# Handing x, mem and the norm gains over in turned layout to a two-block transformer kernel

## The edit

x and mem are also passed transposed, and the 12 gains as two arrays with one column to each 128 values. The transposes of x, mem and the gains on TensorE are gone; ScalarE and VectorE split the turned operands from SBUF. The turned x and the first gains are loaded by ScalarE's queue; SyncE's begins with the first weight unit in two halves, and X and the identity follow after the fourth unit. The turned mem is loaded ahead of mem, which is still loaded for its squares. Both stand in space that others use later.

```diff
@@ SyncE, first retention turn
-                        if first and c == 0:
-                            sp.dma_start(*columns(X, x, u)).then_inc(x_in[u], 16)
-                            if u == 0:
-                                sp.dma_start(ident[:, :], identity).then_inc(ident_in, 16)
-                        load(U + (4 * c + u), rows(w_ret, 512 * u, h * NB + D * c))
-                    if first and c == 0:
+                        if first and c == 0 and u == 0:
+                            half = raw[:, 0].rearrange("p a b n -> p (a b) n")
+                            sp.dma_start(half[:, 0:2, :], rows(w_ret, 0, h * NB, k=2)).then_inc(raw_first, 16)
+                            sp.dma_start(half[:, 2:4, :], rows(w_ret, 256, h * NB, k=2)).then_inc(raw_landed[0], 16)
+                        else:
+                            load(U + (4 * c + u), rows(w_ret, 512 * u, h * NB + D * c))
+                    if first and c == 0:
+                        for u in range(4):
                             sp.dma_start(*columns(X, x, u)).then_inc(x_in[u], 16)
+                        sp.dma_start(ident[:, :], identity).then_inc(ident_in, 16)
                         small_tables()
@@ SyncE, ahead of mem
             sp.wait_ge(group_filled, DO_G[3] + 1)
+            sp.dma_start(memT[:, :, :], mem_turned.rearrange("(k p) s -> p k s", p=P)).then_inc(memT_in, 16)
             for c in range(4):
                 sp.dma_start(*columns(memn, mem, c)).then_inc(mem_in[c], 16)
@@ ScalarE
-            act.dma_start(grow1[G_RET:G_RET + KT, :], ret_norm.rearrange("a (r c) -> (a r) c", c=P)).then_inc(gains0_in, 16)
-            act.wait_ge(att_read, 1)
+            def given_high(src, dst, k0, gain, col, done):
+                for k in range(4):
+                    ins = act.activation(dst[:, k0 % dst.shape[1] + k, :], src[:, k0 + k, :], ACT.Copy,
+                                         scale=gain[:, col + k0 + k:col + k0 + k + 1])
+                    if k % 2:
+                        ins.then_inc(done, 1)
+            act.dma_start(gain1[:, 0:G_FN + KT], gains_a).then_inc(gains1_in, 16)
             for c in range(4):
-                for g in range(2 * c, 2 * c + 2):
-                    group_split(Pos(g), xh, 2 * g, gain1, G_RET + 2 * g)
+                act.dma_start(xT[:, 4 * c:4 * c + 4, :], x_turned[512 * c:512 * (c + 1), :].rearrange(
+                    "(k p) s -> p k s", p=P)).then_inc(xT_in[c], 16)
+            act.wait_ge(gains1_in, 16)
+            for c in range(4):
+                act.wait_ge(xT_in[c], 16)
+                given_high(xT, xh, 4 * c, gain1, G_RET, x_high)
                 split_hi(Pos(c))
...
             def memory_split(c):
-                for g in range(2 * c, 2 * c + 2):
-                    group_split(Pos(MEM_G + g), ah if c < 2 else mh, 2 * g % 8, gain2, G_MEM + 2 * g)
+                given_high(memT, ah if c < 2 else mh, 4 * c, gain2, G_MEM, mem_high)
@@ VectorE
+            def given_low(src, dst, high, k0, gain, col, ready, done):
+                for k in range(4):
+                    if k % 2 == 0:
+                        dve.wait_ge(ready, (k0 + k) // 2 + 1)
+                    at = k0 % dst.shape[1] + k
+                    ins = dve.scalar_tensor_tensor(dst[:, at, :], src[:, k0 + k, :],
+                                                   gain[:, col + k0 + k:col + k0 + k + 1],
+                                                   high[:, at, :].bitcast(F32), ALU.mult, ALU.subtract)
+                    if k % 2:
+                        ins.then_inc(done, 1)
@@ TensorE
-            pe.wait_ge(ident_in, 16)
-            pe.wait_ge(gains0_in, 16)
-            pe.transpose(abank[0][:, 0:KT], grow1[0:KT, :], ident[0:KT, 0:KT]).then_inc(att_filled, 1)
-            for c in range(2):
-                pe.wait_ge(x_in[c], 16)
-                turn_x(Pos(0), c)
...
-                    unit(U + u, J, xh, xl, 4 * u, start=u == 0, stop=u == 3, groups=Pos(2 * u) if first else None)
-                    if first and u < 2:
-                        pe.wait_ge(x_in[2 + u], 16)
-                        turn_x(Pos(0), 2 + u)
-                    if first and u == 2:
-                        turn_gains()
+                    unit(U + u, J, xh, xl, 4 * u, start=u == 0, stop=u == 3, groups=Pos(2 * u) if first else None,
+                         filled=x_low)
...
-            def turn_memory(c):
-                pe.wait_ge(mem_in[c], 16)
-                turn_block(Pos(MEM_G + 2 * c), lambda t: memn[:, t, :], NB * c)
-
-            first_job(Pos(XU), Pos(XJ), Pos(OUT3_G), Pos(OUT3_J), behind=lambda u: turn_memory(u - 2) if u >= 2 else None)
+            first_job(Pos(XU), Pos(XJ), Pos(OUT3_G), Pos(OUT3_J))
...
-                    if n == 0 and u < 2:
-                        turn_memory(2 + u)
-                    elif n == 0 and u == 2:
+                    if n == 0 and u == 2:
```

More of the change, by code:

```diff
@@ L120, in leave, with build @@
         self.pos = Pos(self.top + turns * self.step)
[L123 to L126, removed]
+def build(nc, x, ret_w_in, ret_w_out, pool_w_in, pool_w_grp, pool_b_grp, pool_w_out, final_norm, mem, positions,
+          w_in, w_uq, w_ukv, lambda_q1, lambda_k1, lambda_q2, lambda_k2, w_out, w_xq, w_xk, w_xv, w_xo,
+          w_gate, w_up, w_down, g_final, x_turned, mem_turned, gains_a, gains_b,
           identity, ret_cos, ret_sin, decay, band, inv_freq, out):
@@ L151, in build @@
         sb("operand_place", [P, 2 * KT * SEQ])
+        xT, = stage(("xT", [P, KT, SEQ]))
         ah = sb("ah", [P, 8, SEQ], F32R)
@@ L156, in build @@
         mh, ml = stage(("mh", [P, 8, SEQ], F32R), ("ml", [P, 8, SEQ], F32R))
-        grow1, grow2, lamb, invb, ang, turns, arg = stage(
-            ("grow1", [P, P]), ("grow2", [P, P]), ("lamb", [P, 4, P]), ("invb", [P, 96]),
+        lamb, invb, ang, turns, arg = stage(
+            ("lamb", [P, 4, P]), ("invb", [P, 96]),
             ("ang", [P, TT, 96]), ("turns", [P, 2, TT, 96]), ("arg", [P, 2, TT, 96]))
@@ L226, in build @@
             ("kn", [P, TT, 2, P]), ("mpT", [P, TT, SEQ]))
-        xqn, xqT, xkn, xkT, memn, xv, xp, xpT = stage(
+        xqn, xqT, xkn, xkT, memn, xv, memT = stage(
             ("xqn", [P, TT, NB]), ("xqT", [P, X_HEADS, SEQ]), ("xkn", [P, TT, NB]), ("xkT", [P, X_HEADS, SEQ]),
-            ("memn", [P, TT, D]), ("xv", [P, TT, X_HEADS * X_D]), ("xp", [P, X_HEADS, TT, SEQ]),
-            ("xpT", [P, X_HEADS, TT, SEQ]))
+            ("memn", [P, TT, D]), ("xv", [P, TT, X_HEADS * X_D]), ("memT", [P, KT, SEQ]))
+        xp, xpT = (memT[:, 8 * n:8 * (n + 1), :].rearrange("p (h t) s -> p h t s", h=X_HEADS) for n in range(2))
         sg, fg, gfb, fblk, fT = stage(("sg", [P, TT, NB]), ("fg", [P, TT, NB]), ("gfb", [P, D]),
@@ L252, in build @@
         mem_in, x_in = ([sem(f"{n}_in{c}") for c in range(4)] for n in ("mem", "x"))
-        gains0_in = sem("gains0_in")
+        xT_in, memT_in = [sem(f"xT_in{c}") for c in range(4)], sem("memT_in")
+        x_high, x_low, mem_high, mem_low = sem("x_high"), sem("x_low"), sem("mem_high"), sem("mem_low")
+        raw_first = sem("raw_first")
         gains2_in, gains1_in, tab_in, rcs_in = sem("gains2_in"), sem("gains1_in"), sem("tab_in"), sem("rcs_in")
@@ L265, in build @@
         block = ctx.enter_context(nc.Block())
-        RU, RJ, RG, RQ_, RA = 0, 0, 8, 8, 3
+        RU, RJ, RG, RQ_, RA = 0, 0, 0, 0, 0
         def ret_at(i):
@@ L315, in build @@
         XKU, XVU = XU + 4, XU + 8
-        MEM_G, MEM_Q = OUT3_G + 8, OUT3_Q + 8
-        XQ_G, XK_G = MEM_G + 8, MEM_G + 10
-        XLG, XLQ = XK_G + 2, MEM_Q + 8
+        XQ_G, XK_G = OUT3_G + 8, OUT3_G + 10
+        XLG, XLQ = XK_G + 2, OUT3_Q + 8
         OUT4_U, OUT4_J, OUT4_G, OUT4_Q = XU + 12, XJ + 3, XLG + 6, XLQ + 2
@@ L373, in small_tables @@
                     sp.dma_start(rcs[:, n], table.rearrange("(t p) c -> p t c", p=P)).then_inc(rcs_in, 16)
[L374 to L381, removed]
+                sp.dma_start(gain2[:, 0:G_DF + 2], gains_b).then_inc(gains2_in, 16)
                 for n, v in enumerate((lambda_q1, lambda_k1, lambda_q2, lambda_k2)):
@@ L532, in split_hi @@
             def split_hi(U, n=NB, halves=(0, 1), across=False):
-                act.wait_ge(raw_landed[U % RAW], (U // RAW).value(16, 16))
+                if U.i is None and U.at == 0:
+                    act.wait_ge(raw_first, 16)
+                else:
+                    act.wait_ge(raw_landed[U % RAW], (U // RAW).value(16, 16))
                 for h in halves:
+                    if U.i is None and U.at == 0 and h == 1:
+                        act.wait_ge(raw_landed[0], 16)
                     if not (U.i is None and U.at * 2 + h < HS):
@@ L601, in _ @@
             act.wait_ge(rsk_ready, 1)
-            act.wait_ge(att_read, 3)
             def ret_turn(i):
@@ L856, in memory_split @@
             def memory_split(c):
-                for g in range(2 * c, 2 * c + 2):
```

(52 more changed lines are left out.)

## What the kernel has to compute

```python
def rms_norm(x, g):
    xf = x.astype(jnp.float32)
    y = xf * lax.rsqrt(jnp.mean(xf * xf, axis=-1, keepdims=True) + EPS)
    return (y * g.astype(jnp.float32)).astype(x.dtype)

# first block: a retention layer, then a pooling layer
h = rms_norm(x, g_norm); p = h @ w_in          # 2048 x 12288
...
# second block: attention, cross attention to mem, feed-forward
hx = rms_norm_2(x, g_xattn[layer])
hm = rms_norm_2(mem, g_mem[layer])             # mem is 256 x 2048
xq = (hx @ w_xq[layer]).reshape(b, s, X_HEADS, X_HEAD_DIM)
xk = (hm @ w_xk[layer]).reshape(b, m_len, X_HEADS, X_HEAD_DIM)
xv = (hm @ w_xv[layer]).reshape(b, m_len, X_HEADS, X_HEAD_DIM)
```

## Baseline

| what | value |
|---|---|
| time, median of 3 | 2596.22 us (2596.09 to 2596.59) |
| profiled execution, its own time | 2595.83 us |
| its span | 2594.1 us |
| TensorE busy | 2559.5 us (99%) |
| VectorE busy | 1500.8 us (58%) |
| ScalarE busy | 1194.8 us (46%) |
| main DMA queue, share of 16 engines | 56.4% |
| granted TensorE clock, mean | 0.998 |

### Profiler output for the unedited kernel

One profiled execution on the slowest core, in us unless ns is written; L12 is line 12 of the kernel. 1 busy time (PEld: TensorE's weight loads), 2 busy tenths in 40 slices (PEclk: granted clock), 3 DMA queues, 4 the chain that ended last, 5 costly groups with the idle time before them and its releaser, 6 DMA issues.

```text
span 2594.1 us, 29906 instructions
## 1 busy us (share of the span) xinstructions
PE 2559.5 (99%) x11611; PEld 2123.7 (82%) x11611; DVE 1500.8 (58%) x1858; ACT 1194.8 (46%) x1522; POOL 0.2 (0%) x4
## 2 busy tenths in 40 slices
PE   8999999999999999999999999999999999999997
PEld 7888788888888888888888888888888888888885
DVE  6555555565654545455465766665655555555555
ACT  5454444443455444444445545446544444444443
POOL 0000000000000000000000000000000000000000
PEclk9999999999999999999999999999999999999999
DMA  7545555555556656656555544444466666666663
GB/s 261 181 163 193 179 195 182 177 186 177 178 177 204 192 168 200 195 179 193 190 198 182 190 147 153 163 156 169 168 221 209 208 209 207 209 208 209 210 210 113
DMA packets 255804, 486.96 MB, mean 188 GB/s; under 512 B 9112, under 2 KB 27344, under 8 KB 255440
## 3 DMA queue, kind: packets, MB, share of 16 engines
q1 hardware_dynamic: 255664, 485.47, 56.4%
q10 hardware_dynamic: 32, 0.01, 0.0%
HBM read 477.57 MB, written 7.86 MB: 187 GB/s over the span
## 4 chain that ended last, share of the span: by engine, by line
PE 97%; DVE 1%; ACT 1%; issue 0%; DMA 0%; SPq 0%; ACTq 0%; DVEq 0%
PE job L1598 30%; PE job L1599 30%; PE job L1604 30%; PE group L1621 2%; PE group L1759 1%; ACT junk L530 0%; DMA X<-in_x 0%; ACT hi L539 0%; PE group L1760 0%; PE att L1924 0%; PE att L1655 0%; PE att L1835 0%; PE att L1925 0%; PE group L1946 0%; PE att L1820 0%
## 5 line engine op out<-in xcount | busy, mean ns | idle before, releaser
L960 DVE TENSOR_TENSOR lo<-raw,hi 128x1024 fp32r<-128x1024 f32 (+1 forms) x884 | 1059.8, 1217 | 697.9 <-ACT hi L539 696.8
L539 ACT ACTIVATE hi<-raw 128x1024 fp32r<-128x1024 f32 (+1 forms) x884 | 921.2, 1055 | 1068.6 <-PE job L1604 1067.6
L1598 PE MATMUL job<-hi,xh 128*128 128x512 f32 (+1 forms) x2272 | 892.6, 393 | 0.8 <-ACT hi L539 0.8
L1599 PE MATMUL job<-hi,xl 128*128 128x512 f32 (+1 forms) x2272 | 883.1, 389 | 0.0
L1604 PE MATMUL job<-lo,xh 128*128 128x512 f32 (+1 forms) x2272 | 605.8, 389 | 0.0
L1598 PEld LDWEIGHTS job<-hi,xh 128*128 128x128 f32 x2272 | 427.3, 188 | 89.4 <-issue 1.9
L1599 PEld LDWEIGHTS job<-hi,xl 128*128 128x128 f32 x2272 | 427.6, 188 | 86.9 <-issue 1.9
L1604 PEld LDWEIGHTS job<-lo,xh 128*128 128x128 f32 x2272 | 425.7, 188 | 87.6
L1598 PE MATMUL job<-hi,ah 128*128 128x512 f32 x832 | 326.6, 393 | 1.4 <-DVE al L968 1.4
L1599 PE MATMUL job<-hi,al 128*128 128x512 f32 x832 | 324.2, 390 | 0.0
L1604 PE MATMUL job<-lo,ah 128*128 128x512 f32 x832 | 222.7, 390 | 0.0
(11 more groups left out here) (238 smaller groups left out, 1007.1 us busy)
## 6 DMA issues: line engine op xcount, KB each, us to landing
raw<-in_ret_w_in SPq DMA_DIRECT2D x96, 1024.0 KB, 5.0
raw<-in_pool_w_in SPq DMA_DIRECT2D x64, 1024.0 KB, 5.4
raw<-in_w_gate SPq DMA_DIRECT2D x44, 1024.0 KB, 5.5
raw<-in_w_up SPq DMA_DIRECT2D x44, 1024.0 KB, 5.0
raw<-in_w_down SPq DMA_DIRECT2D x44, 1024.0 KB, 5.0
raw<-in_ret_w_out SPq DMA_DIRECT2D x32, 1024.0 KB, 5.0
raw<-in_pool_w_out SPq DMA_DIRECT2D x32, 1024.0 KB, 5.0
raw<-in_w_in SPq DMA_DIRECT2D x28, 1024.0 KB, 5.2
```

The source lines that it names most:

```text
L539: act.activation(hi[:, (U.at * 2 + h) % HS, :, 0:n], src, ACT.Copy).then_inc(hi_ready, 1)
L960: dve.tensor_tensor(lo[:, (U.at * 2 + h) % LS, :, 0:n], src, hi[:, (U.at * 2 + h) % HS, :, 0:n].bitcast(F32), ALU.subtract).then_inc(lo_re ...
L1598: pe.matmul(o, oh[:, kt, ts], w, start=first and k == 0, stop=False)
L1599: pe.matmul(o, ol[:, kt, ts], w, start=False, stop=False)
```

## Timing with the edit

Change in run time: -0.15%.

The changed kernel takes 2592.61 us (median of 20; 2590.98 to 2594.56) against 2596.35 us before (median of 20; 2595.07 to 2597.07): a ratio of 0.9985, 95% interval 0.9979 to 0.9992. That is 3.7 us less, where 6.8 were forecast. The profiled execution took 2591.59 us, its span is 2589.8 us, 4.3 us under that of before.

A forecast was written before the change was run, and what follows sets the result against it. The prediction took TensorE, busy 99% of the span, to bound the kernel; 3.5 us for mem plus 3.3 us for the start gave 6.8 us less, so 2589.4 us, between 2586.8 and 2592.2.

The forecast's parts named there:

- 3.5 for mem: Stage of mem: 32 transposes leave TensorE, four groups of eight at 0.87 us each, saving 3.5 us.
- 3.3 for the start: First job: starts at about 11.3 us and ends at about 35.3 instead of 38.57, 3.3 us earlier.
- The premise that TensorE has no long gap after the start: Whole kernel: TensorE is busy 99% of the span, so only removed TensorE work and the start can shorten it.
- The 1.1 MB that the first matmul needs: Start: turned x, first loads of 1.1 MB there at about 7.4 us, interpolated between 5.55 and 10.6 us.
- From the landing to the first matmul, 3.9 us: Start: table load 1.28 us, four splits 1.6, first weight half 1.06; first job starts at about 11.3 us.
- The term of 0.6 us for slow first matmuls: First job: matmuls no longer preceded by transposes run slow for longer at the start, adding 0.6 us.
- the sum: First job's length: 26 us before, less transposes 1.7, gain transposes 0.4 and ScalarE wait 0.8, plus 0.6 for slow matmuls.
- The way to no gain: First stage: X landing only at 33 us, squares (6.5 us), root and weight half hold TensorE until 42.4; ends at 2596.5 us.

## Review

### Why the prediction was half right

The forecast was 2589.4 us, 6.8 us less, as 3.5 for mem and 3.3 for the start. The kernel took 2592.61 us, outside the range of 2586.8 to 2592.2, and only 3.7 us less. **Main cause: almost all the gain is mem's 32 transposes leaving TensorE. The start, which was to give as much again, gave 1.0 us in the trace instead of 3.3, because the first quarter of turned x landed 2.4 us later than forecast, and nothing that the medians can tell.** With mem alone handed over turned the kernel took 2592.30 us, 3.9 us under before, as much as the whole change gives.

- *TensorE bounds the kernel, and the transposes of mem are worth 3.5 us: right.* In the traces the stage of mem is 3.4 us shorter. Neither the splits on ScalarE and VectorE nor the 2 MB more of loads added a wait there. The premise that TensorE has no long gap after the start missed one of 4.7 us near the end, before VectorE's last operands are ready; it is as long in the changed kernel, so it takes no part in the difference.
- *The 1.1 MB that the first matmul needs are there at 7.4 us, by interpolation from when 0.5 and 2.1 MB were used before: wrong, and the step that failed.* They landed at 9.85 us in the profiled execution. (The first of the two points is the first use of X, at 5.55 us; the load had landed at 5.0.) The interpolation took for granted that what is needed first is also moved first. In the kernel before, with one queue, that held only roughly: 2.9 MB had been moved (10.62 us at 273 GB/s) when the piece that ends the 2.1 MB was in. Now SyncE's queue loads weights from 0.74 us on and ScalarE's turned x from 1.22 us on, and both share the bandwidth:

```profile
0.00:6.00 6.00, 0.00 (x0) 0.00 (x0) 0.00 (x0) 0.00 (x0) 0.20 (x4) 1.00 0.70 224
6.00:9.85 3.85, 0.00 (x0) 0.00 (x0) 0.00 (x0) 0.00 (x0) 0.00 (x0) 1.00 1.07 375
```

  These are the changed kernel's stretches (stretch, length, busy us of five engines, granted clock, DMA share, GB/s): 6.00 x 0.224 + 3.85 x 0.375 = 2.8 MB had been moved when the 1.1 MB were there. The rest, by the order of the issues, was mostly weights for later. The Trainium skill, "DMA: Bandwidth & Descriptors", section "Issuing engines are not separate DMA queues", says that loads started by different engines run on the same 16 DMA engines and interleave. The trace agrees: with both queues loading, the DMA share is 1.07 in the second stretch. With the later weight loads held back until that quarter was in, it landed at 6.31 us. With turned x laid out in runs of 4 KB instead of 1 KB, and nothing else altered, it landed at 6.77 us and the kernel took 2590.62 us; up to 6.77 us all loads together moved 246 GB/s there and 242 in the changed kernel, so what grew was the quarter's share.
- *From the landing to the first matmul, 3.9 us: right* (9.85 to 13.94, 4.1). The term of 0.6 us for slow first matmuls measured 0.4: the first twelve took 4.56 us from the start of the first to the next one, against 4.12 before.
- *The second job then starts 3.3 us earlier: wrong in size, 1.0 us.* It started at 37.53 us, against 38.57 before and 35.3 forecast. From the first matmul to there the sum had 24.0 us and the trace has 23.6, so the shortfall is the landing, 2.4 us late. A second wait stood behind the first and was not in the sum: with turned x in runs of 4 KB, where it came early, TensorE idled 2.0 us for the fifth weight unit, issued behind X and all small tables. With that unit's load ahead of the tables as well, the second job started at 34.47 us and the kernel took 2589.17 us, 7.0 us under before. That is 3.1 us beyond mem alone, so about the size forecast for the start was there to be had, but it needed two things that the change does not do.
- *The way to no gain, X landing late behind 6 MB and holding the squares: did not happen.* In the changed kernel ScalarE's squares of X never waited for X, and TensorE had no wait at the second job.

What stays open: the profiled executions of the changed kernel and of the one with mem alone lie 0.4 us apart in span (2589.8 and 2590.2), in the direction of a small gain at the start, while the medians lie 0.3 us apart the other way. The changed kernel's times also spread over 3.6 us, against 2.0 before. They go with the granted TensorE clock recorded for each execution: the 7 of 20 at 0.998 took 2591.7 us on average, the 13 below it 2593.0. With mem alone 9 of 11 were at 0.998, and took 2592.1 us. So at the same clock the whole change is 0.5 us ahead of mem alone, about as in the traces. With the weight loads held back until the first quarter was in, the profiled execution was quicker (2590.70 us), but nine of 11 executions were below 0.998 and the median was 2593.14 us. Why more executions have the lower clock there is not shown. One trace shows such a loss near the end: with turned x in runs of 4 KB the mean clock from 2540 to 2560 us was 0.83, against 0.91 in the changed kernel, and from the cross attention's first product to the end it took 785.9 us instead of 785.5. Two traces with the same first loads have the first quarter of x landing at 9.85 and at 7.95 us, so the landing may be another source of spread, which was not tried.

### What to carry to other kernels

When first loads are moved to a second queue, cost the first landing by all that is in flight by then, not by the bytes it needs; keep the later loads off (which moved the landing here, but not the median), or give the urgent tensor the larger runs. And look for the wait behind the wait: freeing the first operand only showed that the fifth weight unit stood behind a row of small tables in its queue. Work taken off the engine that is busy nearly all the time was paid back in full here: mem's transposes, 3.5 us by one row of the trace before, gave 3.4 us in the trace and 3.9 by the medians.

### What the runs showed of the hardware

- While two queues loaded at once, a 0.5 MB load in pieces of 1 KB beside weights in pieces of 2 KB landed at 9.85 us (7.95 in another execution with the same issues), in pieces of 4 KB at 6.77 and 6.49 us. In the first 6.77 us all loads together moved 242 GB/s with the pieces of 1 KB and 246 with those of 4 KB.
- The landing of the same first load moved by 1.9 us between two executions with the same issues ahead of it, which is half of what the whole change is worth.
- Behind TensorE's wait of 4.74 us near the end of the changed kernel the granted clock was 0.50 (1.2 GHz) from 2554 to 2556 us and 1.00 (2.4 GHz) again from 2558 us; its matmuls took 0.63 us and then 0.39.
